# Decay factors of the carried state: loaded per tile, not multiplied and exponentiated per tile

### What is the reference?

```python
a_cum = cumsum(dt * a, axis=2)                       # within a chunk
l_dec = exp(where(causal, a_cum[l] - a_cum[s], -inf))
cb = einsum('bclgn,bcsgn->bclsg', cm, bm)
y_diag = einsum('bclsg,bclsge,bcsgep->bclgep', cb, l_dec, xdt)
...
y_off = einsum('bclgn,bcgepn,bclge->bclgep', cm, h_in, exp(a_cum))
y = y_diag + y_off
y = rms_norm((y + xs * d_skip) * silu(z), norm_w)
```

### What was edited?

`Et` is no longer computed in the scan. In the first phase VectorE copies the turned rows once more, in f32, into a new tile `Ef`; ScalarE takes their exponential in place (16 rows by 256 tokens, twice a block); SyncE stores them in a new DRAM tensor `ed`. In the scan SyncE loads `Et` for each tile by two DMAs, each of which reads one row of 1024 f32 numbers 64 times. The products with `sel`, `sel` itself, the rows `VA` and their load go, and so do the exponentials out of `R0`. Where z blocks are made, ScalarE computes one exponential of a single column behind the SiLUs. The copy of the C B products (`cb_mask`) is made one tile earlier, ahead of the last sum `add_b(t - 1, 1)`.

```diff
+    ed = nc.dram_tensor("ed", [NTILES, 2, 8, 128], F32).ap()
...
+        def act_erows(m):
+            act.wait_ge(ag_ready, m + 1)
+            for q in range(ntil(m) // 2):
+                ins = nc.scalar.activation(out=Ef[64 * q:64 * q + 16, :], in_=Ef[64 * q:64 * q + 16, :], func=AF.Exp)
+            Er_ready.inc(ins)
...
+            nc.vector.tensor_copy(out=Ef[0:w, :], in_=P)
...
-                st_ag.inc(nc.sync.dma_start(out=agd[:, 512 * m + 256 * q:512 * m + 256 * q + 256], in_=V))
+                st_ag.inc(nc.sync.dma_start(out=agd[32:64, 512 * m + 256 * q:512 * m + 256 * q + 256], in_=V[32:64]))
...
+        def sp_erows(m):
+            sp.wait_ge(Er_ready, m + 1)
+            for q in range(ntil(m) // 2):
+                for a in range(2):
+                    st_ag.inc(nc.sync.dma_start(out=ed[4 * m + 2 * q:4 * m + 2 * q + 2, a].rearrange("i k t -> k i t"),
+                                                in_=v3(Ef[64 * q + a:64 * q + 16:2, :], 128)))
...
-            ld_rows[s].inc(nc.sync.dma_start(out=VA[s], in_=agd[0:32, tk]))
...
-            def expo(t):
...
-                if t + 1 < 34:
-                    expo(t + 1)
...
-            def eexp(t):
-                for b in range(2):
-                    act.wait_ge(E_full, 2 * t + b + 1)
-                    act.wait_ge(yoe_ready, max(0, 2 * (t - 1)))
-                    E_ready.inc(nc.scalar.activation(out=Et[t % 2][:, 512 * b:512 * b + 512], in_=R0[:, b * 512:b * 512 + 512], func=AF.Exp))
...
-                if t + 1 < 34:
-                    eexp(t + 1)
+                if 4 <= t < 32:
+                    nc.scalar.activation(out=sB[:, 8:9], in_=epsc, func=AF.Exp)
...
-                dve.wait_ge(E_ready, k + 1)
+                dve.wait_ge(ld_E[t % 2], 32 * (t // 2 + 1))
...
-            nc.vector.tensor_copy(out=v3(sel[:], 64), in_=RmB[0:32, :].unsqueeze(2).to_broadcast([32, 16, 64]))
...
+            cb_mask(1)
             for t in range(35):
-                if t + 1 < 34:
-                    cb_mask(t + 1)
...
                     add_b(t - 1, 0)
+                if t + 2 < 33:
+                    cb_mask(t + 2)
+                if t >= 1:
                     add_b(t - 1, 1)
                 if t == 31:
                     state_init(0)
                     state_init(1)
+                    cb_mask(33)
...
+            def sp_E(t):
+                if t >= 2:
+                    sp.wait_ge(yoe_ready, 2 * (t - 1))
+                sp.wait_ge(st_ag, ST_AG * (t // 4 + 1) if t < 32 else ST_AG * 8 + 48 + 32)
+                for a in range(2):
+                    ld_E[t % 2].inc(nc.sync.dma_start(out=Et[t % 2][64 * a:64 * a + 64, :],
+                                                      in_=ed[t, a].rearrange("k t -> (k t)").partition_broadcast(64)))
+
             sp_aT(0)
+            sp_E(0)
             sp_xr(0)
+            sp_E(1)
             for t in range(37):
                 if t % 2 == 0 and 2 <= t < 32:
                     sp_rows(t // 2 + 1)
                 if t + 2 < 34:
                     sp_rfl(t + 2)
+                if 1 <= t and t + 1 < 34:
+                    sp_E(t + 1)
+                if t == 2:
+                    sp_erows(8)
```

More of the change, by code:

```diff
@@ L164, in build_nc @@
         cvo_p = VagA[:].bitcast(F32)
+        Ef = sb("Ef", (128, 256), F32)
         tailp = sb("tailp", (128, 12, 3), F32)
@@ L265, in build_nc @@
         AG_ready = sem("AG_ready")
+        Er_ready = sem("Er_ready")
         warg_ready = sem("warg_ready")
@@ L306, in build_nc @@
         LG = [b[:, 5632:5888] for b in half]
-        VA = [b[0:32, 5888:6144] for b in half]
         Rfl = [b[:, 6144:8192] for b in half]
@@ L761, in act_cluster @@
             lnd_ready.inc(nc.scalar.activation(out=lnd[:, 0:w], in_=dtc[:, 0:w], func=AF.Ln))
+            if M > 0:
+                act_erows(M - 1)
+        def act_erows(m):
[3 more added lines that the diff above has]
+            Er_ready.inc(ins)
         def act_v(M, i):
@@ L1125, in sp_ag @@
                     st_ag.inc(nc.sync.dma_start(out=dst, in_=v3(V[16 * s:16 * s + 16, :], 128)))
-        ST_AG = 96
+            if m < 8:
+                sp_erows(m)
+        def sp_erows(m):
[4 more added lines that the diff above has]
+                                                in_=v3(Ef[64 * q + a:64 * q + 16:2, :], 128)))
+        ST_AG = 96 + 64
         def z_buffer(m):
@@ L1162, in sp_rows @@
                 sp.wait_ge(D_full, 4 * (2 * f - 2))
-                sp.wait_ge(E_full, 2 * (2 * f - 2))
             sp.wait_ge(st_ag, min(ST_AG * (m + 1), ST_AG * 8 + 48))
@@ L1349, in build_nc @@
         diagD = sb("diagD", (128, 8, 128), BF16)
-        sel = sb("sel", (32, D), BF16)
         Et = [sb("Et%d" % i, (128, D), F32) for i in range(2)]
@@ L1383, in build_nc @@
         M_ready = sem("M_ready")
-        E_full = sem("E_full")
-        E_ready = sem("E_ready")
+        ld_E = [sem("ld_E%d" % i, 16) for i in range(2)]
         yd_full = sem("yd_full")
@@ L1467, in decay @@
                 pe.wait_ge(ld_rfl[t % 2], 32 * (t // 2 + 1))
-                pe.wait_ge(ld_rows[f % 2], 32 * (f // 2 + 1))
+                pe.wait_ge(ld_rows[f % 2], 16 * (f // 2 + 1))
                 pe.wait_ge(rows_set, t + 1 if t < 2 else 2 if t < 32 else t - 29)
@@ L1473, in decay @@
                 read_Q[b] = (L_ready, 4 * t + g + 1)
-            def expo(t):
-                f, r = t // 2, t % 2
-                pe.wait_ge(ld_rows[f % 2], 32 * (f // 2 + 1))
-                pe.wait_ge(sel_set, 1)
-                for b in range(2):
[L1480 to L1486, removed]
             def inner(t, g):
@@ L1578, in pe_scan @@
                 decay(0, g, (g + 1) % 2)
-            expo(0)
             for t in range(35):
@@ L1683, in act_scan @@
             dec_ready.inc(nc.scalar.activation(out=wdec[:], in_=wdec[:], func=AF.Exp))
-            eexp(0)
+            act_erows(8)
             state_copy(0)
```

### What does the profiler show before the change?

One profiled execution on the slowest core, in us unless ns is written; L12 is line 12 of the kernel. 1 busy time (PEld: TensorE's weight loads), 2 busy tenths in 40 slices (PEclk: granted clock), 3 DMA queues, 4 the chain that ended last, 5 costly groups with the idle time before them and its releaser, 6 DMA issues.

```text
span 1250.7 us, 23787 instructions; the slowest of 8 cores (1238.6 to 1250.7 us)
## 1 busy us (share of the span) xinstructions
PE 1143.8 (91%) x7112; PEld 587.0 (47%) x7112; DVE 871.5 (70%) x1359; ACT 729.8 (58%) x1280; POOL 445.9 (36%) x348
## 2 busy tenths in 40 slices
PE   4868999999999999999979799999999999999865
PEld 3433444444444444444456354555555555555543
DVE  2554886978788787868765487666677766677643
ACT  5344656455473746445545447777777777777532
POOL 4312322313242323224434434444444444444342
PEclk9978999999999999999989699999999999999988
DMA  8999454545455362514463957566756565466232
GB/s 243 166 172 178 131 160 130 135 156 128 153 132 172 97 194 75 145 64 115 136 153 109 275 149 193 146 182 153 177 144 183 163 154 170 143 172 168 81 119 85
DMA packets 210875, 187.70 MB, mean 150 GB/s; under 512 B 83225, under 2 KB 185197, under 8 KB 208574
## 3 DMA queue, kind: packets, MB, share of 16 engines
q1 hardware_dynamic: 193806, 170.44, 47.3%
q0 software_dynamic: 16944, 15.73, 8.5%
HBM read 112.44 MB, written 69.36 MB: 145 GB/s over the span
## 4 chain that ended last, share of the span: by engine, by line
PE 66%; DVE 9%; issue 8%; ACT 8%; DMA 6%; SPq 1%; POOL 1%; DVEq 0%; ACTq 0%; POOLq 0%
PE R L656 16%; PE MO L1541 9%; PE MO L1550 9%; PE R L1450 7%; DVE acc L967 5%; PE R L627 4%; PE R L628 4%; PE R L1471 3%; DMA Wx<-w_in 2%; PE R L1502 2%; PE R L1512 2%; DMA XF<-xp 2%; ACT raw L794 2%; PE R L1483 1%; PE R L1559 1%
## 5 line engine op out<-in xcount | busy, mean ns | idle before, releaser
L967 DVE SCALAR_TENSOR_TENSOR acc<-raw,cst,acc 128x512 f32<-128x512 bf16 (+1 forms) x324 | 277.4, 861 | 71.3 <-ACT raw L794 31.4
L656 PE MATMUL R<-xT,Wx 128*128 128x512 bf16 (+1 forms) x864 | 194.2, 373 | 9.2 <-ACT raw L794 7.6
L1099 POOL TENSOR_TENSOR aTr<-mx,ug 128x512 bf16<-128x512 f32 (+1 forms) x72 | 86.8, 1206 | 317.8 <-DVE mx L1007 317.7
L1852 POOL TENSOR_TENSOR XR<-XR,nf_bc 128x1024 f32<-128x1024 f32 x34 | 80.0, 2354 | 286.6 <-ACT XR L1663 286.6
L656 PE MATMUL R<-xT,Wg 128*128 128x512 bf16 (+1 forms) x576 | 133.3, 376 | 8.8 <-DVE ug L1000 7.1
L656 PE MATMUL R<-xT,Wu 128*128 128x512 bf16 (+1 forms) x576 | 130.3, 369 | 10.2 <-DVE ug L1000 10.2
L1541 PE MATMUL MO<-Wo,aT 128*128 128x512 bf16 x544 | 129.9, 382 | 0.1
L656 PEld LDWEIGHTS R<-xT,Wx 128*128 128x128 bf16 x864 | 81.1, 99 | 95.3 <-issue 18.9
L1550 PE MATMUL MO<-Wo,bT 128*128 128x512 bf16 x544 | 125.1, 383 | 0.6 <-DVE XR L1745 0.6
L786 ACT ACTIVATE acc<-R,cst 128x512 f32<-128x512 f32 (+1 forms) x108 | 81.2, 752 | 75.5 <-PE R L656 72.1
L767 ACT COPY VS<-R 128x1024 f32<-128x1024 f32 x34 | 34.2, 1013 | 142.2 <-PE R L628 142.2
(11 more groups left out here) (250 smaller groups left out, 2008.5 us busy)
## 6 DMA issues: line engine op xcount, KB each, us to landing
XF<-xp SPq DMA_DIRECT2D x32, 512.0 KB, 4.9
XR<-xp SPq DMA_DIRECT2D x32, 512.0 KB, 4.0
yp<-XR SPq DMA_DIRECT2D x32, 512.0 KB, 2.7
actd<-actb SPq DMA_DIRECT2D x96, 128.0 KB, 1.9
aT<-atd SPq DMA_DIRECT2D x17, 512.0 KB, 4.9
xtd<-xT SPq DMA_DIRECT2D x8, 1024.0 KB, 7.4
atd<-aTr SPq DMA_DIRECT2D x64, 128.0 KB, 3.7
xT<-xtd SPq DMA_DIRECT2D x8, 1024.0 KB, 6.3
```

Of the source, the lines that this page charges most:

```text
L656: ins = nc.tensor.matmul(P[:, 0:T], lhsT=W[:, kk, c * 128:(c + 1) * 128], rhs=X[:, kk, 0:T], start=(kk == 0), stop=(kk == 7))
L967: ins = nc.vector.scalar_tensor_tensor(out=A, in0=src, scalar=cwb[:, p, k:k + 1], in1=A, op0=ALU.mult, op1=ALU.add)
L1099: aT_ready.inc(nc.gpsimd.tensor_tensor(out=aTr[h % 4][:, 0:T], in0=mx[:, h % 2, 0:T], in1=ug[h % 2][:, 0:T], op=ALU.mult))
L1852: fin_ready.inc(nc.gpsimd.tensor_tensor(out=XR[(t - 2) % 3][:], in0=XR[(t - 2) % 3][:], in1=nf_bc[:], op=ALU.mult))
```

### How fast was the old version?

| | |
|---|---|
| time, median of 3 runs | 1256.85 us (1256.17 to 1343.83) |
| the profiled execution, its own time | 1251.73 us |
| its span (slowest core) | 1250.7 us |
| TensorE busy | 1143.8 us (91%) |
| VectorE busy | 871.5 us (70%) |
| ScalarE busy | 729.8 us (58%) |
| GpSimd busy | 445.9 us (36%) |
| chain that ended last | PE 66%, DVE 9%, issue 8%, ACT 8%, DMA 6% |
| DMA | 187.70 MB, mean 150 GB/s |

### Did it help?

The edit cost 1.0% of the run time.

The changed kernel took 1272.29 us (median of 7 runs), the kernel before 1258.94 us in the runs beside it: a ratio of 1.0102 with a 95% interval of 1.0084 to 1.0119. It is 1% slower, some 13 us. Runs in which one die ran at a lower clock are left out of this ratio.

What follows compares the result with a forecast made beforehand. The prediction took TensorE to set the pace in the second phase. Its terms, -18.7 - 5 + 4 + 2 = -17.7 us, gave 1239 us, range 1230 to 1252 us.

Steps and rivals of the forecast that it cites:

- The products removed from TensorE: Scan, TensorE's chain: eight small products that spread the exponents go, 0.55 us a tile times 34 tiles, 18.7 us less.
- The earlier C B copy: Scan: copy ahead of the last sum closes the gap between state products and next decay product; 0.15 us a tile, about 5 us.
- The exponentials removed from ScalarE: Scan: two exponentials a tile go, but ScalarE was busy only 29.48 of 40 us, so nothing was counted.
- The added loads hide in the steady stretch: Scan: 512 KB a tile lands in 4.0 us, asked some ten us before use; DMA share rises by roughly a tenth.
- At the start they cost 4 us: Start of the scan: two more loads, 1 MB at 280 GB/s, are 3.7 us and do not hide; 4 us charged.
- The first phase loses 2 us: First phase: a VectorE copy and two ScalarE exponentials per block, partly on its chain; 2 us more, an estimate.
- The strongest way to the other side: Scan: added loads delay the tile's own loads or arrive late; TensorE waits 1 us in each of 34 tiles, 1273 us.

### Why was the prediction wrong?

The change was forecast at 1239 us, 18 us faster, in a range of 1230 to 1252 us. It came out at 1272 us, 1.0% slower. It removes work from TensorE in the second phase, the scan, and adds work to the first phase, to SyncE's queue and to the DMA engines. In what follows the first phase ends at the scan's first C B product, the start of the scan runs from there to the first Gram product (each tile's product of its gated output with itself), and tiles 4 to 31 are those that also make z blocks. Stage times are means of the eight cores in one profiled execution.

**The main cause of the slowdown is the work added to the first phase, above all the stores of the exponentials.** Put into the kernel before by itself, with the scan untouched, that work made the kernel 1.05% slower (1268.38 us against 1256.0). Of its parts, the stores alone cost 0.82% (10 us) and the exponentials alone 0.25% (3 us, an interval from nothing to 0.51%). The second cause is the first load of the factors: with these loads left out the changed kernel was 0.74% (9 us) faster. Why the gain in the scan did not outweigh the two is the third finding: of 18.7 us removed, 1.7 us arrived in the stages.

- *The products removed from TensorE, 0.55 us in each of 34 tiles, are worth 18.7 us.* This is the step that failed by most. The forecast read a busy share of 39.67 of 40 us and a chain made of TensorE alone as if no other loop were near. There was one: from the state's product through VectorE's sums, ScalarE's copy and final scaling to the exponential that frees the bank of the third decay product, 9.8 us in the kernel after. TensorE's own work over the same stretch was 10.26 us before (882.08 to 892.34 us), so only 0.4 us was free; without the products and the gap it is 9.22 us, as the kernel with the loop shortened shows. And the next two decay products, each waiting for its exponential, took 0.87 us (883.15 to 884.01) where they had taken 0.55 us (892.34 to 892.89), which left about 0.15 us a tile. With one VectorE product of 0.68 us moved behind the state sum, out of this loop, the same removal brought 15.3 us in tiles 4 to 31 (411.2 to 395.9 us) instead of 2.7 us (412.8 to 410.1), and a tile fell from 15.03 to 14.42 us. The size of the removed work was right; that it lay alone on the path was not.
- *The earlier C B copy is worth 5 us.* The gap before the second decay product did close in the changed kernel with the moved product, where TensorE sets the pace. In the changed kernel as it was, that gain fell into the same hole. The earlier copy was not run alone, so its own worth is not known.
- *The exponentials removed from ScalarE are worth nothing.* Right in effect: ScalarE's part of the loop comes after the place where they stood, behind a wait for VectorE.
- *The added loads hide in the steady stretch.* Right: without them tiles 4 to 31 took 409.1 us against 410.1 us. Their share of the DMA engines was sized at a tenth and is 0.22 (0.81 against 0.59).
- *At the start they cost 4 us.* Right in kind, half the size: the start grew from 40.3 to 48.1 us, and it is 39.2 us without the loads. The forecast counted the bytes of two loads at the rate of the stretch. In fact the first load, asked for at 706.71 us on the slowest core, had landed only at 728.99 us, about when the 4 MB of weights beside it had come (725.85 us), and everything in tile 0 stands behind it. That the weights are the reason is read from these times and was not tested.
- *The first phase loses 2 us.* The step that decides the sign: it lost 10.9 us (677.5 to 688.4). The forecast counted the instructions on VectorE and ScalarE and left out SyncE's queue. Four stores of small rows take 2.8 us to issue, and the transposed load of the next block waits behind them. TensorE's waits for that load between 120 and 600 us were 0 to 0.9 us before, 5.7 to 10.7 us with the stores alone and 2.9 to 7.8 us in the changed kernel. The exponentials add 5.5 us to TensorE's waits for ScalarE there and take 3.0 us from its waits for VectorE.
- *The strongest way to the other side was said to be loads that come late in every tile.* Its number, 1273 us, is close to the time by luck: with all of these loads out, TensorE still waited for ScalarE's exponentials 15.7 us between 760 and 1140 us (16.2 us with them).

The sum as it came out in the stages: +10.9 in the first phase where +2 was forecast, +7.8 at the start where +4 was, -1.7 in the rest where -23.7 was. Together that is +17.0 us in two profiled executions, and the timed runs say 13 us. The difference is of the size by which executions differ (two with the same first phase were 2.3 us apart in it), and the timed runs put the gain of the removal above what the stages show, so the 1.7 us is the least certain of the three.

TensorE was busy 376.44 of 380 us in the kernel before (99%, 760 to 1140 us), and still the loop beside it was only 0.4 us a tile away: a busy share says nothing of how close the next limit is.

### What carries over to other kernels?

Before pricing work that leaves the busiest engine, measure the next loop: take a point where the engine hands a result away and the point where it needs the answer back, and compare its own work between the two with the time that the others take. What is removed beyond that slack buys nothing until the other loop is shortened too, and then one line can free all of it, as it did here (2.7 us before the line was moved, 15.3 us after). Price a moved computation where it lands as well: an extra store on an in-order queue costs what stands behind it, here a transposed load behind 2.8 us of stores in each block. And look at what else is loading when a phase first uses a new load: here 4 MB of weights were under way, and the load took 22 us.

### What did the runs show of the hardware that was not expected?

- The loads of `Et` read one 4 KB row 64 times for each 256 KB. 17.8 MB of them took the DMA share of the scan from 0.59 (the changed kernel without them) to 0.81, for 33 GB/s more (164 to 197), while 164 GB/s of the other traffic went with 0.59. A 256 KB load landed in 5.6 us in the median, longer than the 4.7 us of a plain 512 KB load in the same kernel. Other landings grew too: `aT` from 4.9 us in the kernel before to 7.0 us. TensorE's tiles 4 to 31 grew by 1.0 us with all this (409.1 to 410.1 us).
- A wait that an engine already had can absorb a later delay: the two exponentials, 0.8 us in each block, added 5.5 us to one wait of TensorE and took 3.0 us from the next.
- At the start of the scan TensorE's granted clock was at its lower level (1.2 GHz) in both kernels: on the slowest core from about 698 to 719 us before and from about 710 to 741 us after, so it fell ahead of the 15 us wait and stayed down through it. The same four products took 0.59 us there and 0.39 us in the steady stretch, at 1.00.
- A product of VectorE can stand behind one of GpSimd. The product of the decay factors with C B (bf16, 128 x 1024) took 0.68 us when no GpSimd product overlapped it. When it began while one was running, it ended 0.55 us after that one's end in at least nine of ten cases (all cores, 750 to 1150 us, six of the kernels told of here), and took up to 2.4 us. In the lines below, of the kernel after, GpSimd ends at 885.01 us and VectorE at 885.55 us. The first of the two such products of a tile took 1.23 us in the mean before and 1.83 us after, and on the slowest core both together took 69.0 us before and 83.0 us after, which is nearly all of VectorE's 14.5 us more. It cost nothing here: VectorE waits 2.91 us for TensorE behind it.

```profile
882.66 2.35 POOL L1850 TENSOR_TENSOR XR<-XR,nf_bc 128x1024 f32<-128x1024 f32 x1 [8.51 <-ACT XR L1659]
...
883.66 1.89 DVE L1735 TENSOR_TENSOR Mt<-Mt,CBm 128x1024 bf16<-128x1024 bf16 x1
```
